# Gate panels of a hybrid encoder layer: half inside the attention heads, or all sixteen behind them

### What does this kernel compute?

```python
def mixing_block(u, w_in, b_gate, ...):              # u: 1024 x 1024
    proj = u @ w_in                                  # panels of 128 columns: h, b, c, q, k, v: 4 each; gates: 16
    hc, bc, cc, q, k, v, gates = jnp.split(proj, offs, axis=-1)
    inner = cc * hc
    conv = ...                                       # three taps along the sequence
    y_conv = (bc * conv) @ w_conv_out
    ...                                              # 4 heads; 8 blocks of 128 queries each:
    s1 = einsum(q1b, k1) * scale + bias              # 128 x 1024
    s2 = einsum(q2b, k2) * scale + bias
    a = softmax(s1) - lam * softmax(s2)
    o = einsum(a, v)
    o = rmsnorm(o, subln_g) * (1.0 - lam_init)
    y_attn = o @ w_attn_out
    g = sigmoid(gates + b_gate)                      # two branches of 1024 columns
    merged = (g[:, :, 0] * y_conv + g[:, :, 1] * y_attn)
    return merged @ w_o
```

### What was edited?

The gate panels leave the turn of a head: a turn has twelve panel halves, and all sixteen gate panels run behind the heads (two turns in AFTER, six in the loop). In the turn, h1, c0, c1, b0, the product AV0 and b1 stand between a block's X and its M. The weights' ring, the semaphores' counts and the gates' indices follow.

```diff
-TURN = steps("C7 q0 O0 q1 T7 TL7 k0 AV1 k1 v0 O1 v1 S0 VT0 h0 X0 M0 C0 h1 S1 X1 T0 M1 TL0 C1 c0 S2 X2 T1 M2 "
-             "TL1 C2 c1 S3 X3 b0 T2 M3 TL2 C3 b1 S4 X4 g0 T3 M4 TL3 C4 g1 AV0 S5 X5 T4 M5 TL4 C5 g2 S6 X6 T5 "
-             "M6 TL5 C6 g3 S7 X7 T6 M7 TL6")
+TURN = steps("C7 q0 O0 q1 T7 TL7 k0 AV1 k1 v0 O1 v1 S0 VT0 h0 X0 M0 C0 S1 X1 h1 T0 M1 TL0 C1 S2 X2 c0 T1 M2 TL1 "
+             "C2 S3 X3 c1 T2 M3 TL2 C3 S4 X4 T3 b0 M4 TL3 C4 S5 X5 AV0 T4 M5 TL4 C5 S6 X6 b1 T5 M6 TL5 C6 S7 X7 "
+             "T6 M7 TL6")
...
-HEAD_PANELS = len(PANELS) - 1 + GATE_PANELS
+HEAD_PANELS = len(PANELS) - 1
...
-            with sp.Fori(HEADS, GATE_TURNS) as i:
+            with sp.Fori(0, GATE_TURNS) as i:
                 for g in range(GATE_PANELS):
                     w_in_panel(...)
...
-                            wait(pe, gate_ready, i * GATE_UNITS - (1 - h))
+                            wait(pe, z_ready, i * 2 - (1 - h))
...
-                        elif n < 2 and not after:
-                            pe.wait_ge(z_ready, i * 2 + (1 + h))
+                        elif n < 2 and isinstance(i, int) and i == HEADS:
+                            pe.wait_ge(z_ready, HEADS * 2 - (1 - h))
...
-            with pe.Fori(HEADS + len(AFTER), GATE_TURNS) as i:
+            with pe.Fori(HEADS + len(AFTER), HEADS + GATE_TURNS) as i:
                 walk(i, [("g", n) for n in range(GATE_UNITS)], True)
```

More of the change, by code:

```diff
@@ L159, in unit_of @@
     if after:
-        return i * (2 * GATE_PANELS) + (2 * HEADS * (len(PANELS) - 1) + n)
+        return (i - HEADS) * (2 * GATE_PANELS) + (HEADS * HEAD_UNITS + n)
     return i * HEAD_UNITS + (2 * PANELS.index(kind) + n)
 def panel_of(i, kind, n, after=False, ahead=0):
-    per, first = (GATE_PANELS, HEADS * (len(PANELS) - 1)) if after else (HEAD_PANELS, PANELS.index(kind))
+    per, first = (GATE_PANELS, HEADS * (HEAD_PANELS - GATE_PANELS)) if after else (HEAD_PANELS, PANELS.index(kind))
     j = first + n // 2 + ahead
@@ L492, in head_panels @@
                 columns = [i + col // P for col in (COL_Q, COL_K, COL_V, COL_H, COL_C, COL_B)]
-                columns += [i * GATE_PANELS + (COL_G // P + g) for g in range(GATE_PANELS)]
                 for j in js:
@@ L750, in walk @@
                             pe.wait_ge(c_ready, i * 2 + (1 + h))
-                        elif n < 2 and not after:
-                            pe.wait_ge(z_ready, i * 2 + (1 + h))
+                        elif n < 2 and isinstance(i, int) and i == HEADS:
+                            pe.wait_ge(z_ready, HEADS * 2 - (1 - h))
                         else:
-                            pe.wait_ge(gate_ready, i * GATE_UNITS + (n - 1))
+                            pe.wait_ge(gate_ready, (i - HEADS) * GATE_UNITS + (n - 1))
                         needs = {}
@@ L1055, in walk @@
                             if n == 0:
-                                act.wait_ge(bias_ready, i + 1)
-                            wait(act, gate_stored[h], i * (16 * GATE_PANELS) + 16 * (n // 2))
+                                act.wait_ge(bias_ready, i - HEADS + 1)
+                            wait(act, gate_stored[h], (i - HEADS) * (16 * GATE_PANELS) + 16 * (n // 2))
                             nc.scalar.activation(staging[h][:], psum[:, h], ACT.Tanh, scale=0.5,
                                                  bias=gate_bias[:, n // 2:n // 2 + 1]).then_inc(gate_ready, 1)
-                            act.wait_ge(gate_ready, i * GATE_UNITS + (n + 1))
-                            act.dma_start(one(gates.rearrange("b k p s -> p (b k) s"), i * GATE_PANELS + n // 2)
+                            act.wait_ge(gate_ready, (i - HEADS) * GATE_UNITS + (n + 1))
+                            act.dma_start(one(gates.rearrange("b k p s -> p (b k) s"), (i - HEADS) * GATE_PANELS + n // 2)
                                           [:, half_cols[h]], staging[h][:]).then_inc(gate_stored[h], 16)
@@ L1100, in _ @@
             nc.scalar.preload_act_table(ACT.Tanh)
-            with act.Fori(HEADS + len(AFTER), GATE_TURNS) as i:
+            with act.Fori(HEADS + len(AFTER), HEADS + GATE_TURNS) as i:
                 walk(i, [("g", n) for n in range(GATE_UNITS)], True)
@@ L1479, in walk @@
                                               ).then_inc(z_ready, 1)
[L1480 to L1483, removed]
+                        if (kind, n) == ("g", 0):
+                            wait(dve, gate_ready, (i - HEADS) * GATE_UNITS)
+                            vec.tensor_scalar(gate_bias[:], par[:, bass.ds((i - HEADS) * GATE_PANELS + PAR_B, GATE_PANELS)],
+                                              0.5, None, ALU.mult).then_inc(bias_ready, 1)
                         if h == 1:
@@ L1568, in _ @@
                 walk(HEADS + n, steps, True)
-            with dve.Fori(HEADS + len(AFTER), GATE_TURNS) as i:
+            with dve.Fori(HEADS + len(AFTER), HEADS + GATE_TURNS) as i:
                 walk(i, [("g", n) for n in range(GATE_UNITS)], True)
```

### Where does the old version spend its time?

One profiled execution on the slowest core, in us unless ns is written; L12 is line 12 of the kernel. 1 busy time (PEld: TensorE's weight loads), 2 busy tenths in 40 slices (PEclk: granted clock), 3 DMA queues, 4 the chain that ended last, 5 costly groups with the idle time before them and its releaser, 6 DMA issues.

```text
span 1434.7 us, 17064 instructions
## 1 busy us (share of the span) xinstructions
PE 1394.5 (97%) x6281; PEld 1131.5 (79%) x6281; DVE 924.4 (64%) x1306; ACT 567.0 (40%) x871; POOL 111.3 (8%) x73
## 2 busy tenths in 40 slices
PE   5999999999999999999999999999999999999997
PEld 4877778777787777878788877888888877888886
DVE  6485576757657664156555698667774677775576
ACT  5434443533434454211233344333332444454453
POOL 0000000000000000000000143323333100000000
PEclk9999999999999999999999999999999999999999
DMA  5211111111111112344542155444444955336333
GB/s 166 59 30 59 42 33 60 44 29 44 58 29 29 58 66 74 103 154 143 192 165 72 44 169 161 143 152 161 161 147 148 387 199 170 102 97 226 95 111 132
DMA packets 141463, 161.96 MB, mean 113 GB/s; under 512 B 6813, under 2 KB 88922, under 8 KB 141274
## 3 DMA queue, kind: packets, MB, share of 16 engines
q1 hardware_dynamic: 135392, 148.40, 32.1%
q10 hardware_dynamic: 6010, 12.75, 2.3%
HBM read 114.98 MB, written 46.14 MB: 112 GB/s over the span
## 4 chain that ended last, share of the span: by engine, by line
PE 76%; DVE 10%; ACT 5%; issue 5%; DMA 4%; SPq 0%; ACTq 0%; DVEq 0%
PE psum L711 40%; PE psum L890 17%; PE psum L951 12%; DMA f_raw<-f_scratch 3%; PE psum L781 2%; PE psum L766 1%; PE psum L879 1%; DVE op L1749 1%; DVE v L1769 1%; PE psum L770 1%; DVE t_sum L1665 1%; DVE op L1752 1%; DVE v L1876 1%; ACT op L1253 1%; ACT w_hi L993 1%
## 5 line engine op out<-in xcount | busy, mean ns | idle before, releaser
L951 PE MATMUL psum<-op 128*128 128x512 f32 x1344 | 307.7, 390 | 2.9 <-DVE op L1752 2.6
L951 PEld LDWEIGHTS psum<-op 128*128 128x128 f32 x1344 | 251.4, 188 | 59.0 <-issue 4.4
L711 PE MATMUL psum<-act_hi,w_hi 128*128 128x512 f32 x640 | 257.8, 403 | 2.6 <-ACT staging L1059 2.3
L711 PE MATMUL psum<-act_hi,w_lo 128*128 128x512 f32 x640 | 250.4, 391 | 0.0
L711 PE MATMUL psum<-act_lo,w_hi 128*128 128x512 f32 x640 | 250.0, 391 | 0.0
L711 PEld LDWEIGHTS psum<-act_hi,w_hi 128*128 128x128 f32 x640 | 120.6, 188 | 31.7 <-issue 8.3
L711 PEld LDWEIGHTS psum<-act_hi,w_lo 128*128 128x128 f32 x640 | 120.5, 188 | 25.8
L711 PEld LDWEIGHTS psum<-act_lo,w_hi 128*128 128x128 f32 x640 | 120.8, 189 | 25.4 <-issue 1.9
L1749 DVE TENSOR_TENSOR op<-v,op 128x512 fp32r<-128x512 f32 x112 | 78.3, 699 | 71.1 <-ACT op L1253 71.1
L1396 DVE TENSOR_TENSOR w_lo<-w_raw,w_hi 128x1024 fp32r<-128x1024 f32 x52 | 65.1, 1252 | 82.0 <-ACT w_hi L993 80.2
L1253 ACT ACTIVATE op<-v 128x512 fp32r<-128x512 f32 x112 | 70.4, 628 | 118.2 <-DVE v L1769 69.1
(11 more groups left out here) (218 smaller groups left out, 2470.2 us busy)
## 6 DMA issues: line engine op xcount, KB each, us to landing
f_raw<-f_scratch SPq DMA_DIRECT2D x112, 256.0 KB, 2.7
w_raw<-in_w_in SPq DMA_DIRECT2D x40, 512.0 KB
w_raw<-in_w_ff SPq DMA_DIRECT2D x32, 512.0 KB, 4.9
f_scratch<-f_out SPq DMA_DIRECT2D x56, 256.0 KB, 2.3
gates_scratch<-staging ACTq DMA_DIRECT2D x32, 256.0 KB, 2.0
gate_in<-gates_scratch SPq DMA_DIRECT2D x16, 512.0 KB, 4.2
v<-in_w_ff SPq DMA_DIRECT2D x8, 1024.0 KB, 7.9
v<-in_w_ff SPq DMA_DIRECT2D x4, 2048.0 KB, 10.4
```

Source lines behind the costliest of these rows:

```text
L711: mm = nc.tensor.matmul(bank, stat(a, kt), moving(b, kt), start=(n == 0), stop=(n == len(terms) - 1))
L951: mm = nc.tensor.matmul(psum[:, (X_BANK, Z_BANK)[m % 2][t]], op[n % SLOTS][:, 2 + a, token_cols(t)], op[n % SLOTS][:, b], start=(m in (0, ...
```

### What were the times without the change?

| what | value |
|---|---|
| time, median of three runs | 1437.19 us |
| time of the profiled execution | 1436.46 us |
| its span in the trace | 1434.7 us |
| TensorE, VectorE, ScalarE busy | 97%, 64%, 40% of the span |
| TensorE busy from 140 to 240 us, among the heads | 99.33 of 100 us, granted clock 1.00 |
| TensorE busy from 240 to 340 us, among the heads | 99.17 of 100 us, granted clock 1.00 |
| VectorE busy in the same stretches | 68.04 and 65.54 of 100 us |
| chain that ended last, by engine | PE 76%, DVE 10%, ACT 5% |

### What did the forecast say?

The prediction took TensorE to bound the heads, with the gate halves keeping their price behind them. Idle waits of some 22 us a head, 88 in four heads, added to 1437 gave 1525 us; it predicted 1524 us, range 1492 to 1552.

### What happened to the run time?

The kernel now needs 8.8% more time.

| what | before | after |
|---|---|---|
| time, median | 1437.43 us (1435.66 to 1437.87) | 1562.99 us (1562.21 to 1564.0) |
| ratio, 95% interval | | 1.0876 [1.0858, 1.0895] |
| span of the profiled execution | 1434.7 us | 1560.5 us |
| mean granted clock of TensorE over the span | 0.994 | 0.964 |

The kernel is 125.6 us slower. The range of the prediction ended at 1552 us.

What follows compares the result with a forecast made beforehand.

Steps and rivals of the forecast that it cites:

- The serial loop: In the heads, TensorE's panel half, VectorE's work on it and M (1.22 us) run serially; only the 0.9 us transpose hides any.
- 1437 + 88 = 1525: Whole kernel: the time before plus the predicted TensorE idle time in four heads gives 1525 us.
- the 88 us: TensorE's idle time in the heads: some 22 us a head, 88 us in four heads.
- S2, behind h1: Block 2's scores: the split waits for the half, 1.06 us on ScalarE, 1.22 on VectorE, then M: about 3.1 us idle.
- S3, behind c0: Block 3's scores: a multiply of 0.69 us and M, less the transpose: about 1.2 us idle.
- S4, behind c1: Block 4's scores: 5.7 us from the multiply to the split's end, then M: about 6.1 us idle.
- T3 and S5, around b0: Around panel half b0, which stands behind block 4's transpose: 2.2 us idle ahead of T3, 2.2 behind b0, together 4.4.
- T4 and S6, behind AV0: Behind the product AV0: ScalarE's square, VectorE's copy and M leave TensorE about 2 us idle.
- S7, behind b1: Scores behind panel half b1: the split waits for ScalarE's 1.06 us, then VectorE's 1.22, then M: about 3.1 us idle.
- T6: Transpose that waits for C6 with no panel half between: 2.2 us idle.
- The strongest way to the other side: VectorE, busy two thirds of the time, ends its panel-half work under TensorE's everywhere: 1437 us; chance of within 0.2%: 0.02.

### Why was the prediction right in kind and too low?

The main cause of the 125.6 us is that TensorE, which walks its list in order and had been busy 99 of 100 us in the heads, now waits there for VectorE and ScalarE: 88.4 us of waits in the trace, where the same lines waited 1.8 us before. On top of that its clock fell to half in and behind these waits. With the clock held up by idle matmuls the same kernel took 1536.6 instead of 1563.0 us: 26.4 us of the loss are the clock, and 99.8 us remain without it.

- **The serial loop was right.** The prediction said that with a half panel between X and M (the row maxima of a block's two maps; the end of M releases the next scores), the product on TensorE, VectorE's part of it and M form one loop that only a transpose of 0.9 us hides. In the trace M3 starts as the low part of the split behind c1 ends (237.3 us), and the scores start as M3 ends (238.5 us). With the gate halves left in the heads and the panel halves moved there alone, the kernel took 1511.3 us, with the same three waits of 4.5, 1.3 and 6.1 us.
- **The first step that failed is the sum "1437 + 88 = 1525": it took every matmul at the pace of the kernel before.** It had no term for the granted clock, though the sum itself had TensorE idle some 22 us a head. In the heads the mean clock fell from 1.00 to 0.90, some 106 us at 1.2 GHz instead of 2.4. With 83 idle matmuls a head in the waits the clock stayed at 1.00 and 26.4 us came back.
- **The second is the 88 us themselves: some waits were taken too short, and that they agree with the 88.4 us seen is luck.** One head of the kernel after, against the prediction:

| wait of TensorE | predicted us | measured us |
|---|---|---|
| S1, behind h0 | 0 | 0.74 |
| S2, behind h1 | 3.1 | 4.51 |
| S3, behind c0 | 1.2 | 1.33 |
| S4, behind c1 | 6.1 | 6.15 |
| T3 and S5, around b0 | 4.4 | 0.88 + 2.02 |
| T4 and S6, behind AV0 | 2 | 1.50 + 1.33 |
| S7, behind b1 | 3.1 | 2.69 |
| T6 | 2.2 | 1.14 |
| together | 22.1 | 22.3 |

  S stands for a block's scores and T for its transpose. The wait behind h1 was taken too short: ahead of the high part of the split, ScalarE first runs an exponential (1.15 us) and the copy of h1 (0.58 us). The wait of S1 was left out, and those around AV0 came to 2.83 us, not 2. T3 and T6 seem too long only because the scores ahead of them ran at half clock, 2.07 instead of 1.08 us for the first four matmuls of S4, and used up part of the wait: with the two longest waits filled, T3 waited 2.23 us behind scores at full clock, as predicted. T6 starts 4.10 us behind the start of S7 with the clock up or down, as T3 does behind S4, so its wait at full clock would be some 2.2 us too.
- **Together the two steps account for most of the gap.** At full clock the waits of a head would be some 24.7 us, 97 in four heads (those of the first are shorter): an estimate from the table with 2.2 us for T3 and for T6. The kernel with its clock held up lost 99.8 us, so the predicted waits were some 10 us too low, and the clock's 26.4 us come on top. A few us more or less, such as the slower start of a group behind a wait (its scores take 1.20 instead of 1.08 us), were not taken apart.
- **The strongest way to the other side was rightly held unlikely.** VectorE is idle a third of the time in the heads, but its slack does not fall where TensorE needs it. With the gates behind the heads and the panel halves ahead of X, where VectorE's part overlaps with the next product, the kernel took 1502.3 us: 60.7 us, about half of the loss, came back, and 65.5 us were still lost with the gate halves gone from the heads. With the gate halves kept and the panels moved, 74.3 us were lost. The two overlap, and neither alone is the whole.

On the clock, the Trainium skill ("TensorE: Matmul & The Clock Gate", section "HAM oscillation — how this bites in real kernels") describes a kernel whose matmuls come in bursts between waits: each burst starts cold, and the loss is half of the time spent throttled. The trace agrees on the first for the long waits: the scores behind the waits of 4.5 and 6.1 us take 2.1 instead of 1.1 us in the head that is shown, while those behind 1.3 us take 1.2. By the page's second rule the 106 us would cost some 53 us, an estimate from that page; the filled kernel got back 26.4 us, and the measurement decides: here part of the half clock fell within the waits, and part of the slow work ran in time that would have been waited anyway.

### What carries over to other kernels?

Work that looks movable on a busy in-order engine may be the cover of another engine's chain: before moving it, write down for each block what the engine would reach next, and which wait ends last there. In these runs cover counted only in the place of the wait, and halves further down the list left it as it was. So put the producer's half ahead of the consumer's chain (here ahead of X), not inside the loop that releases the next block. And where a forecast gives TensorE waits of several microseconds per block, price the matmuls behind them at half clock as well, and subtract what of that falls into time that it waits anyway. A sum of waits that fits the trace may fit by luck: compare it term by term, at one clock.

### What did the runs show of the hardware?

Adding 332 matmuls of no use made the kernel 26.4 us faster, since the granted clock in the heads went from 0.90 to 1.00. The fall of the clock is not a plain function of one wait: the same wait of 2.02 us ahead of S5 in the changed kernel was followed by scores of 1.70 us in one head and of 1.21 us in the next, and in the kernel with the two longest waits filled, whose other waits in the heads were at most 2.7 us, the mean clock in the heads was 0.96, some 41 us at half clock. The clock also fell while TensorE was idle: in the wait of 6.1 us it stood at 0.50 for the last microsecond before the scores.
